# All feed-forward up units of a two-block transformer read unnormed chunks; each bank is multiplied by the inverse roots

### Which function is being tuned?

```python
def rms_norm_2(x, w):
    x32 = x.astype(jnp.float32)
    y = x32 * lax.rsqrt(jnp.mean(x32 * x32, axis=-1, keepdims=True) + EPS)
    return (y * w.astype(jnp.float32)).astype(x.dtype)

def conv_ffn(h, w_up, conv_w, conv_b, w_down):          # D_FF = 2816, CONV_WIDTH = 3
    s = h.shape[1]
    u = h @ w_up
    u_pad = jnp.pad(u, ((0, 0), (CONV_WIDTH - 1, 0), (0, 0)))
    u = conv_b + conv_w[0] * u_pad[:, 0:s] + conv_w[1] * u_pad[:, 1:1 + s] + conv_w[2] * u_pad[:, 2:2 + s]
    gate = u[..., :D_FF]
    val = u[..., D_FF:]
    return (jax.nn.silu(gate) * val) @ w_down

h = rms_norm_2(x, norm_ffn_w[l])
x = x + conv_ffn(h, ffn_w_up[l], ffn_conv_w[l], ffn_conv_b[l], ffn_w_down[l])
```

### Which lines change?

All 44 up units read `ah` and `al`. The second set, with the work that made it on VectorE, ScalarE and GpSimd, is dropped. VectorE multiplies every up bank by the inverse roots in place before the taps. Its loop now runs over all pairs of a group, with 16 linked steps a turn in place of 12; the peeled first turn is gone. `rms(1)`, which `norm_shared` called, is called in its place.

```diff
@@ -397,8 +397,6 @@
 
 
     uc = at("uc", 48, [P, 2, 2, S])
-    fh = at("fh", w0 + 48, [P, DC, S], F32R)
-    fl = at("fl", w0 + 32, [P, DC, S], F32R)
     ah_f = at("ah_f", 16, [P, DC, S])
 
 
@@ -544,8 +542,8 @@
 
         return 4 + 2 * (n % 2) + n // 4, n // 2 % 2 * 256 + pair * P
 
-    NORMS = ("nsa_in", "mlp0", "swa_in", "mlp1", "mix_in", "mem", "xq", "ffn_plain", "ffn")
-    SHARED = [name for name in NORMS if name not in ("nsa_in", "mem", "xq", "ffn_plain")]
+    NORMS = ("nsa_in", "mlp0", "swa_in", "mlp1", "mix_in", "mem", "xq", "ffn")
+    SHARED = [name for name in NORMS if name not in ("nsa_in", "mem", "xq", "ffn")]
     POOL_LOWS = (1, 3, 5)
     POOL_ADDS = 6
     A_READY, n_dve, n_pool = {}, 0, 0
@@ -866,10 +864,6 @@
             add_scaled(n, 6)
             low_of_norm(name, shift, 5)
 
-        def lows_of_norm(name, high, to):
-            for c in POOL_LOWS:
-                low_of_norm(name, False, c, high, to)
-
         over_units(pool, 0, FIRST["nsa_out"] + RING, low)
         attention(PLAN_NSA)
         over_units(pool, FIRST["nsa_out"] + RING, FIRST["mlp0"] + RING, low)
@@ -886,7 +880,6 @@
         over_units(pool, FIRST["mlp1"] + RING, FIRST["mix_in"] + RING, low)
         added_norm(3, "mix_in", shift=False)
         over_units(pool, FIRST["mix_in"] + RING, FIRST["ffn"] + RING, low)
-        lows_of_norm("ffn", fh, fl)
         over_units(pool, FIRST["ffn"] + RING, UNITS, low)
 
 
@@ -1526,11 +1519,10 @@
             n = FF_GROUPS[grp]
             if what == "up":
                 if grp == 0:
-                    gemm_first(u, ah, al, "ffn_plain", between=sums_of_xo)
-                    gemm(u + 3, 1, fh, fl, ready=A_READY["ffn"])
-                    gemm(u + 4, 2 * n - 4, fh, fl)
+                    gemm_first(u, ah, al, "ffn", between=sums_of_xo)
+                    gemm(u + 3, 2 * n - 3, ah, al)
                 else:
-                    gemm(u, 2 * n, fh, fl)
+                    gemm(u, 2 * n, ah, al)
                 u += 2 * n
             else:
                 ready = (hid_made, 64 + sum(FF_GROUPS[:grp]))
@@ -2388,13 +2380,11 @@
         add_out(lambda c: plain_low(c) if c < DC - 1 else None)
         inverse = rs[:, 0]
 
-        def begun():
-            plain_low(DC - 1)
-            normed[0] += 1
-            dve.wait_ge(spread, stds[0])
-            link(v.tensor_copy(inverse, ps[:, 5]))
-        norm_shared("ffn", small_at("norm_ffn"), None, high=fh, to=fl, aside=True, begun=begun)
-        dve.wait_ge(*A_READY["ffn"][POOL_LOWS[-1]])
+        rms(1)
+        plain_low(DC - 1)
+        normed[0] += 1
+        dve.wait_ge(spread, stds[0])
+        link(v.tensor_copy(inverse, ps[:, 5]))
 
         def taps(o, bk, c):
 
@@ -2410,14 +2400,13 @@
             if what == "up":
                 n = FF_GROUPS[grp]
 
-                def two_chunks(it, k0, plain=0):
+                def two_chunks(it, k0):
 
                     for j in range(RING):
                         dve.wait_ge(unit_used, it * RING + (units[0] + j + 1))
                         c = it * 2 + (c0 + j // 2)
                         o, bk = uc[:, j // 2, j % 2], ps[:, (banks[0] + j) % RING]
-                        if j < plain:
-                            link(v.tensor_tensor(bk, bk, inverse, ALU.mult))
+                        link(v.tensor_tensor(bk, bk, inverse, ALU.mult))
                         taps(o, bk, bass.ds(c + FF_CHUNKS * (j % 2), 1))
                         if j % 2:
 
@@ -2429,16 +2418,10 @@
                             link(v.tensor_copy(hid_h, uc[:, j // 2, 1:2]))
                             v.tensor_tensor(hl[:, bass.ds(k, 1)], uc[:, j // 2, 1:2], hid_h.bitcast(F32),
                                             ALU.subtract).then_inc(hid_made, 1)
-                turns, k0 = n // 2, 0
-                if grp == 0:
-                    two_chunks(0, 0, plain=3)
-                    banks[0] += RING
-                    units[0] += RING
-                    turns, k0, c0, n = turns - 1, 2, c0 + 2, n - 2
-                with dve.Fori(0, turns) as it:
-                    chain.enter(it, 12)
-                    two_chunks(it, k0)
-                    chain.leave(turns)
+                with dve.Fori(0, n // 2) as it:
+                    chain.enter(it, 16)
+                    two_chunks(it, 0)
+                    chain.leave(n // 2)
                 banks[0] += 2 * n
                 units[0] += 2 * n
                 c0 += n
@@ -2835,7 +2818,6 @@
             a.activation(ah[:, c], x[:, c], ACT.Copy, scale=small("norm_ffn")[:, c:c + 1]).then_inc(high_made, 1)
         highs_and_squares(FIRST["xo"], x, n, beside=plain_high)
         n += UNITS_OUT
-        highs_of_norm(fh, n=n, aside=True)
 
         u = FIRST["ffn"]
         c0 = 0
```

### What does the profiler show before the change?

The page is one execution under the profiler, slowest core; times in us unless marked ns, Lnnn a source line. Parts: engine busy times, 40 slices in busy tenths (PEclk is TensorE's granted clock), DMA queues, the critical chain, the costliest instruction groups (busy, mean ns, idle before and its releaser), DMA issues.

```text
span 2046.0 us, 26728 instructions
## 1 busy us (share of the span) xinstructions
PE 1967.1 (96%) x10152; PEld 1612.7 (79%) x10152; DVE 1130.2 (55%) x1741; ACT 701.9 (34%) x1225; POOL 944.1 (46%) x552
## 2 busy tenths in 40 slices
PE   6998999899999999998999999899999999999997
PEld 5887777788888877776888888788797788888885
DVE  7675775973545567766322313786463368345163
ACT  3353654432222233554322223342343342222222
POOL 1465553465444445554544444542373244444442
PEclk9999999999999998999999999999999999999998
DMA  7775331545555524621332323222342123222321
GB/s 289 237 216 170 107 104 48 200 162 189 195 176 196 173 63 129 196 91 59 114 93 95 100 93 94 72 75 71 103 145 82 64 72 121 93 93 96 100 93 62
DMA packets 79987, 252.19 MB, mean 123 GB/s; under 512 B 12160, under 2 KB 12672, under 8 KB 79616
## 3 DMA queue, kind: packets, MB, share of 16 engines
q1 hardware_dynamic: 79872, 250.61, 37.4%
HBM read 235.21 MB, written 15.37 MB: 122 GB/s over the span
## 4 chain that ended last, share of the span: by engine, by line
PE 73%; issue 12%; POOL 7%; DVE 4%; ACT 3%; POOLq 0%; DVEq 0%; ACTq 0%
PE ps L909 20%; PE ps L911 20%; PE ps L910 20%; POOL wl L800 5%; PE ps L1182 2%; PE ps L1122 2%; PE ps L1154 2%; ACT pr L2627 2%; PE ps L1453 1%; DVE st L1908 1%; POOL al L856 1%; PE ps L1478 1%; POOL x L848 1%; PE ps L977 1%; PE ps L957 0%
## 5 line engine op out<-in xcount | busy, mean ns | idle before, releaser
L800 POOL TENSOR_TENSOR wl<-raw,wh 128x1024 fp32r<-128x1024 f32 x309 | 770.0, 2498 | 953.1 <-ACT wh L2482 952.9
L2482 ACT CAST wh<-raw 128x1024 fp32r<-128x1024 f32 x309 | 322.4, 1049 | 909.6 <-PE ps L911 843.9
L909 PE MATMUL ps<-ah,wh 128*128 128x512 f32 x904 | 358.0, 396 | 1.4 <-DVE pair L1838 1.4
L910 PE MATMUL ps<-ah,wl 128*128 128x512 f32 x904 | 353.2, 391 | 0.0
L911 PE MATMUL ps<-al,wh 128*128 128x512 f32 x904 | 353.1, 391 | 0.0
L909 PE MATMUL ps<-hh,wh 128*128 128x512 f32 x688 | 270.7, 393 | 1.9 <-DVE hl L2430 1.7
L911 PE MATMUL ps<-hl,wh 128*128 128x512 f32 x688 | 270.0, 392 | 0.0
L910 PE MATMUL ps<-hh,wl 128*128 128x512 f32 x688 | 268.3, 390 | 0.0
L909 PEld LDWEIGHTS ps<-ah,wh 128*128 128x128 f32 x904 | 170.6, 189 | 40.3 <-issue 2.8
L911 PEld LDWEIGHTS ps<-al,wh 128*128 128x128 f32 x904 | 170.4, 189 | 36.1
L910 PEld LDWEIGHTS ps<-ah,wl 128*128 128x128 f32 x904 | 170.3, 188 | 36.2 <-issue 1.5
(11 more groups left out here) (393 smaller groups left out, 3246.4 us busy)
## 6 DMA issues: line engine op xcount, KB each, us to landing
raw<-in_units SPq DMA_DIRECT2D x309, 512.0 KB, 3.5
ada_mlp<-in_ada SPq DMA_DIRECT2D x64, 512.0 KB, 3.5
ada<-in_ada SPq DMA_DIRECT2D x16, 512.0 KB, 16.3
qs<-qscr SPq DMA_DIRECT2D x32, 256.0 KB, 3.6
ada_in<-in_ada SPq DMA_DIRECT2D x16, 512.0 KB, 3.6
ks<-kscr SPq DMA_DIRECT2D x24, 256.0 KB, 4.8
x<-in_xT SPq DMA_DIRECT2D x1, 2048.0 KB, 13.4
qscr<-rot_h SPq DMA_DIRECT2D x16, 128.0 KB, 2.3
```

What stands on the lines that cost most here:

```text
L800: nc.gpsimd.tensor_tensor(wl[:, slot], raw[:, slot], wh[:, slot].bitcast(F32), ALU.subtract).then_inc(lo_done, 1)
L909: nc.tensor.matmul(out_ap, wh[:, slot, k], high[:, k0 + k], start=first and k == 0, stop=False)
L910: nc.tensor.matmul(out_ap, wl[:, slot, k], high[:, k0 + k], start=False, stop=False)
L2482: a.copy(wh[:, slot], raw[:, slot]).then_inc(hi_done, 1)
```

### How fast was the old version?

| what | value |
|---|---|
| three runs | 2047.95, 2048.92, 2049.0 us; median 2048.92 |
| profiled execution: its own time, its span | 2048.27 us, 2046.0 us |
| granted TensorE clock, mean of the span | 0.982 |
| busy TensorE (PE) | 1967.1 us (96%) |
| busy VectorE (DVE) | 1130.2 us (55%) |
| busy ScalarE (ACT) | 701.9 us (34%) |
| busy GpSimd (POOL) | 944.1 us (46%) |

### Did it help?

Run time went up by 0.62%.

The changed kernel takes 2060.84 us (median of 5 runs, 2059.21 to 2065.55) against 2048.92: ratio 1.0062, 95% interval 1.0052 to 1.0073, slower by 11.9 us.

A forecast was written before the change was run, and what follows sets the result against it. TensorE was taken to bound the feed-forward. 2048.9 us before, plus 8.2 for TensorE's longer wait in group 0, plus 1.7 for the tails of groups 1 and 2, gave 2058.8; stated 2058.5 us, range 2051.2 to 2062.5.

The forecast's parts named there:

- the dropped norm: Feed-forward: the removed norm was hidden behind a TensorE busy throughout, so dropping it gives nothing back.
- collisions with the lows: Up group 0: VectorE's SBUF-only operations collide with GpSimd's weight lows, 2 us a pair, so VectorE stays behind.
- The reason given for the collisions coming back each time: Up group 0: the next weight lows come at TensorE's pace, so pair after pair runs into them.
- The lag: Up group 0: VectorE starts 10.6 us behind and stays near 9.8; the last pair starts at 1758.8.
- A pair without a collision: VectorE's work on a pair of up units with two multiplies: 8.8 us, against TensorE's 11.0.
- the forecast's own 0.2 us a pair: Up group 0: a pair with a 2 us collision takes VectorE 10.8 us, hardly less than TensorE's 11.0.
- The longer wait: End of group 0: the last pair ends at 1767.7, TensorE's down unit runs out at 1759.5; some 8.2 us longer.
- The tails of groups 1 and 2: After the last up unit of groups 1 and 2: only the tail grows, 0.85 us each, 1.7 us together.

### Why was the prediction right in sum, and where its steps missed?

The main cause: in the first group of up units VectorE starts 10.6 us late, because the first three banks come at once. With two multiplies a pair of up units, its work takes 9.0 us a pair. In six of the eight pairs its cast to the high half (`hh`) also ran into the weight lows (`wl`) that GpSimd makes, which cost 2.0 us more; in the first pair the subtraction for the low half did. That is 11.0 us a pair against TensorE's 10.9, so the lag stays until the end of the group, and TensorE waits 2.0 and then 7.9 us for the last two chunks. With the product kept in PSUM, so that the cast no longer reads SBUF, the kernel took 2050.7 us in place of 2060.84; with GpSimd's lows of that group cut to an eighth it took 2051.0; with the group's 13 added multiplies left out, 2048.4. The first two take away 10 of the 11.9 us, the third all of them.

- That the dropped norm gives nothing back held. It ran on VectorE, ScalarE and GpSimd while TensorE was busy without a gap: from the start of the first up unit to the start of the fourth TensorE took 18.09 us with the norm and without it (1664.93 to 1683.02, and 1667.14 to 1685.23). With only the first three banks multiplied the kernel took 2046.75 us, 0.9993 of the time before (0.9983 to 1.0002), and what shows there is the faster matmuls, not the norm.
- That VectorE would stay behind in group 0, through collisions with the lows, held, and so did their size. The forecast put a collision at 2 us a pair; the cast took some 2.46 us in six pairs in place of 0.43. In the first pair it was the subtraction for the low half that stretched, from 0.69 to 2.68 us, and in the last pair nothing did.
- The reason given for the collisions coming back each time missed, so this step came out right partly by luck. The forecast had the lows come at TensorE's pace. In the trace they come at VectorE's: ScalarE waits up to 8.4 us for VectorE's taps before the SiLU, and its weight casts stand behind the SiLU. So while VectorE lags this far, the collision is tied to VectorE's own place in the turn; in group 1, where VectorE was on time and ScalarE's weight casts waited for TensorE, the cast took 427 ns. In the kernel before VectorE collided too, but with its shorter turn it still gained on TensorE. This is read from the traces; no run moved the weight casts ahead of the SiLU, so that this alone would end the collisions is not shown.
- The lag was mis-sized: forecast near 9.8 us at the last pair, it was 11.6 (that pair started at 1762.14, and its first bank was done at 1750.5). A pair without a collision was put at 8.8 us and took 9.0, with one at 10.8 and took 11.0, and TensorE's pair took 10.9 in place of 11.0; so over seven pairs the lag grew by 1.0 us instead of shrinking by 0.8 (the forecast's own 0.2 us a pair would have made that 1.4). The longer wait was forecast at 8.2 us and is 10.0: counted from the fourth up unit, the last low half was ready 1.2 us later than forecast, and TensorE would have reached the last chunk 0.7 us earlier, by its faster matmuls. That the seventh chunk came late as well split the wait in two and did not lengthen it.
- The tails of groups 1 and 2 were forecast at 0.85 us each and are 0.7 each.
- Two terms were left out, and that they nearly cancel is luck. After the 7.9 us wait the granted clock was 0.58 over 5 us; of nine matmul starts the first came 0.59 us after the one before and the others 0.43 us apart, the 1.2 GHz level, which cost 1.8 us. And matmuls that read the unnormed set start 226.7 ns apart, those that read the normed set 228.9: 2.2 us less over 984 of them.

The steps together: the wait was forecast 1.8 us too small, the two tails 0.3 too large, and the two terms left out come to 0.4 less. That is 1.1 us of the 2.0 between the 2058.8 us that the forecast's terms add up to (it gave 2058.5) and the 2060.84 measured; the rest is smaller than the uncertainty of the ratio (2059.6 to 2063.9 us).

The Trainium skill, page "SBUF — State Buffer", section "Who interferes with whom", says that VectorE shares a pair of SBUF ports with GpSimd, that a copy or cast in a two-port mode contends with GpSimd for it, and that whichever issues first has the pair for its whole instruction while the other blocks. It also says that a VectorE instruction with two SBUF inputs contends with a GpSimd instruction that reads SBUF, and one with at most one SBUF input, outside those modes, does not. The traces agree: the cast from SBUF took 2.46 us beside the lows and 427 ns without them, and the subtraction with both inputs in SBUF 2.68 us beside them and 0.69 without, while the multiply with the SiLU, one input in PSUM, took 0.69 us inside the same lows. The Trainium skill, page "VectorE: DVE Perf Modes", section "Mode 2×_2P — use both read ports for one tensor", says that an operand in PSUM rules that mode out. That agrees too: from PSUM the cast took 692 ns inside a low and outside, slower alone than 427 and never held up.

### What carries over to other kernels?

An engine whose share of busy time is 56% can still be the one that ends last, if it starts a stage with a lag and its slack per turn is smaller than what it loses to a neighbour in each turn: here 1.9 us of slack (9.0 us of work against a pace of 10.9) and 2.0 us lost. Before adding work to such a loop, compare the turn with the pace of the engine that feeds it, under the collisions that the trace shows, not alone. And look at what starts the neighbour: here it was the loop's own progress, through another engine's program order, which makes a chance collision a fixed one; a product left in PSUM was enough to get out of its way.

### What did the runs show of the hardware that was not expected?

- The rate of float32r matmuls (128x128 by 128x512) depended a little on which buffer they read: they started 226.7 ns apart from the unnormed set (`ah`, `al`), 228.9 from the normed set (`fh`, `fl`), and 228.9 from the hidden chunks (`hh`, `hl`) in both kernels. What in the buffers makes the difference was not tried.
- A wait of the same length did not always leave the same clock: after 2.26 us of idle TensorE in group 2 the granted clock was 1.00 in the changed kernel; with GpSimd's lows of group 0 cut to an eighth the same wait was followed, 1.5 us after the resumption, by 3.4 us at 0.51.
